# A third slot for the expert weight blocks, and one operand of the gate products moved to VectorE

## What was changed

Three edits. (1) From block 18 on the weight blocks use three slots in turn: the two of `ur` and a third, `u_third`, which lies in the space that the hidden values of a pass leave free; SyncE issues the load of block g+3 where it issued that of g+2. (2) Of the 144 quads, the low half of `oneB` is made by GpSimd for the first POOL_LOWS = 48 only, and for the 96 of the second pass by VectorE, right behind `oneA`. (3) The gathered values lead the rows by LEAD = 56, not 32, and from block 198 on 11/4 rows a block are added, not 5/2, so that ROWS1 is 231 and 281 rows are left to the output stage.

```diff
-ROW_LAG = 4
+LEAD = 56
+POOL_LOWS = (DENSE0 - GATE0) * QUADS_EACH
...
-    return early + late * 5 // 2
+    return early + late * 11 // 4
...
+    def u_slot(g):
+
+        return g % 2 if g < OWN0 else (g - OWN0) % 3
...
     def split_high(e, g):
-        e.wait_ge(sem(f"u_in_{g % 2}"), (g // 2 + 1) * 16)
+        e.wait_ge(sem(f"u_in_{u_slot(g)}"), u_loads(g) * 16)
...
+                    if g == DENSE0:
+                        e.wait_ge(sem(f"hid_out_{(g - 1) % 2}"), PK // 2 * 16)
...
             for n in quads_of(g):
-                if n + 2 < QUADS:
+                if n + 2 < POOL_LOWS:
                     operand_low(e, n + 2)
...
-                    if i < ACTS:
+                    if i < LEAD:
                         act_fetched(e, i)
...
+            if n >= POOL_LOWS:
+                e.wait_ge(sem("c_low"), n)
+                e.wait_ge(sem("c_plain"), n + 1)
+                nc.vector.tensor_tensor(oneB[:, n % 2, :, 1, :], plain[:, n % 2, :, :], wide(selT[:, 2, tok], 128),
+                                        ALU.mult).then_inc(sem("c_low"), 1)
...
-        if i + ACTS < PICKY * HK:
-            act_fetched(e, i + ACTS)
+        if i + LEAD < PICKY * HK:
+            act_fetched(e, i + LEAD)
...
             def block_in(g):
-                if g >= 2:
-                    sp.wait_ge(sem("u_lo"), g - 1)
+                if g == OWN0 + 2:
+                    sp.wait_ge(sem("keys_mm"), 3 * NQB)
+                elif g >= 2:
+                    sp.wait_ge(sem("u_lo"), g - 2 if g > OWN0 + 2 else g - 1)
...
             for g in range(NB):
-                if g + 2 < NB:
+                if g < OWN0:
                     block_in(g + 2)
+                if g == OWN0:
+                    block_in(g + 2)
+                if OWN0 <= g and g + 3 < NB:
+                    block_in(g + 3)
```

More of the change, by code:

```diff
@@ L256, in hymba_step_kernel @@
     hid = sb("hid", [128, 2, T])
+    cursor[0] = at_hid
+    hid_o = sb("hid_o", [128, 2, SP_T])
+    cursor[0] = at_hid
+    hid_f = sb("hid_f", [128, 2, TD])
+    u_third = sb("u_third", [128, D])
+    assert at_hid + 2 * T * 4 >= cursor[0]
+    cursor[0] = at_hid + 2 * T * 4
     at_sel = cursor[0]
@@ L1302, in h_bank, with u_of, u_loads, hid_of @@
         return (first(g) + k) % 4
+    def u_slot(g):
+        return g % 2 if g < OWN0 else (g - OWN0) % 3
+    def u_of(g):
+        return u_third[:, :] if u_slot(g) == 2 else ur[:, u_slot(g), :]
+    def u_loads(g):
+        return sum(1 for j in range(g + 1) if u_slot(j) == u_slot(g))
+    def hid_of(g):
+        return hid[:, g % 2, :] if g < OWN0 else hid_o[:, g % 2, :] if g < DENSE0 else hid_f[:, g % 2, :]
     def hidden_block(e, g):
@@ L1378, in split_high @@
     def split_high(e, g):
-        e.wait_ge(sem(f"u_in_{g % 2}"), (g // 2 + 1) * 16)
+        e.wait_ge(sem(f"u_in_{u_slot(g)}"), u_loads(g) * 16)
         need(e, "hidden", first(g - 1) if g >= 2 else 0)
-        nc.scalar.activation(uh[:, g % 2, :], ur[:, g % 2, :], ACT.Copy).then_inc(sem("u_hi"), 1)
+        nc.scalar.activation(uh[:, g % 2, :], u_of(g), ACT.Copy).then_inc(sem("u_hi"), 1)
     def quad_gates(n, part):
@@ L1440, in h_act @@
                     split_high(e, g + 2)
-                nc.scalar.activation(hid[:, g % 2, o:o + w], ps[:, h_bank(g, k), 0:w],
+                at = o - (SP_T if g >= DENSE0 else 0)
+                nc.scalar.activation(hid_of(g)[:, at:at + w], ps[:, h_bank(g, k), 0:w],
                                      ACT.Copy if g < NQB else ACT.Gelu_apprx_tanh).then_inc(sem("gelu"), 1)
@@ L1469, in split_low @@
         e.wait_ge(sem("u_hi"), g + 1)
-        nc.gpsimd.tensor_tensor(ul[:, g % 2, :], ur[:, g % 2, :], uh[:, g % 2, :].bitcast(F32), ALU.subtract).then_inc(sem("u_lo"), 1)
+        nc.gpsimd.tensor_tensor(ul[:, g % 2, :], u_of(g), uh[:, g % 2, :].bitcast(F32), ALU.subtract).then_inc(sem("u_lo"), 1)
     def dense_split_low(e, g):
@@ L1474, in dense_split_low @@
         e.wait_ge(sem("u_lo"), g)
-        nc.vector.tensor_tensor(ul[:, g % 2, :], ur[:, g % 2, :], uh[:, g % 2, :].bitcast(F32), ALU.subtract).then_inc(sem("u_lo"), 1)
+        nc.vector.tensor_tensor(ul[:, g % 2, :], u_of(g), uh[:, g % 2, :].bitcast(F32), ALU.subtract).then_inc(sem("u_lo"), 1)
     def operand_low(e, n):
@@ L1987, in block_in @@
             def block_in(g):
-                if g >= 2:
-                    sp.wait_ge(sem("u_lo"), g - 1)
+                if g == OWN0 + 2:
+                    sp.wait_ge(sem("keys_mm"), 3 * NQB)
+                elif g >= 2:
+                    sp.wait_ge(sem("u_lo"), g - 2 if g > OWN0 + 2 else g - 1)
                 if g < NQB:
-                    load(ur[:, g % 2, :].rearrange("p (c k) -> p c k", c=DC), wq[:, :, g * 128:(g + 1) * 128], f"u_in_{g % 2}")
+                    load(u_of(g).rearrange("p (c k) -> p c k", c=DC), wq[:, :, g * 128:(g + 1) * 128], f"u_in_{u_slot(g)}")
                 else:
-                    load(ur[:, g % 2, :], u_t[:, (g - NQB) % PK, :], f"u_in_{g % 2}")
+                    load(u_of(g), u_t[:, (g - NQB) % PK, :], f"u_in_{u_slot(g)}")
             for i, t in enumerate(ORD):
@@ L2039, in _ @@
                     if g < DENSE0:
-                        load(own_hidden(g - OWN0), hid[:, g % 2, 0:SP_T], f"hid_out_{g % 2}")
+                        load(own_hidden(g - OWN0), hid_of(g), f"hid_out_{g % 2}")
                     else:
-                        load(hid_d[g - DENSE0], hid[:, g % 2, SP_T:T], f"hid_out_{g % 2}")
+                        load(hid_d[g - DENSE0], hid_of(g), f"hid_out_{g % 2}")
                 if g == DENSE0 + 2:
```

## The program it belongs to

```python
q = (xt @ w_q).reshape(PEER_BLOCK, PEER_HEADS, 2, PEER_HALF)
s = jnp.einsum('thpc,hpnc->thpn', q, keys).astype(jnp.float32)
s1, i1 = lax.top_k(s[:, :, 0], PEER_TOPK)
s2, i2 = lax.top_k(s[:, :, 1], PEER_TOPK)
...
sc, pos = lax.top_k(cand, PEER_TOPK)
eidx = jnp.take_along_axis(cidx, pos, axis=-1)
gate = jax.nn.softmax(sc, axis=-1)
act = jax.nn.gelu(jnp.einsum('thkd,td->thk', e_u[eidx], xt).astype(jnp.float32))
w = (gate * act).astype(xt.dtype)
return jnp.einsum('thk,thkd->td', w, e_v[eidx])
```

## Baseline

| | us |
|---|---|
| median of 3 runs | 3797.48 (3795.67 to 3809.28) |
| the profiled execution | 3817.44 |
| its span | 3814.7 |
| mixing block and memory attention, query blocks | 0 to about 980 |
| first pass | about 980 to 1790 |
| second pass | about 1790 to 2803 |
| output stage | about 2803 to 3815 |

### Its profile

The page is one execution under the profiler, slowest core; times in us unless marked ns, Lnnn a source line. Parts: engine busy times, 40 slices in busy tenths (PEclk is TensorE's granted clock), DMA queues, the critical chain, the costliest instruction groups (busy, mean ns, idle before and its releaser), DMA issues. The chain is left out here.

```text
span 3814.7 us, 48962 instructions
## 1 busy us (share of the span) xinstructions
PE 3467.9 (91%) x18442; PEld 2882.4 (76%) x18442; DVE 2333.4 (61%) x4168; ACT 1125.3 (29%) x2180; POOL 1889.2 (50%) x1430
## 2 busy tenths in 40 slices
PE   7999999999999999999999988888888888888888
PEld 5666567799877777778899987888877676776676
DVE  3333223411699787477788645655567777877786
ACT  2222212211232323366666522222222222222222
POOL 0000001011344444476776556777758888888861
PEclk9999999999999999999999999999999999999999
DMA  5000130111233334356687888888888888899894
GB/s 212 0 0 0 65 144 31 42 43 38 92 127 133 128 129 133 127 157 181 186 237 236 240 271 277 272 274 269 272 284 304 306 304 300 309 316 311 300 350 157
DMA packets 396628, 720.88 MB, mean 189 GB/s; under 512 B 188192, under 2 KB 206120, under 8 KB 395368
## 3 DMA queue, kind: packets, MB, share of 16 engines
q1 hardware_dynamic: 158696, 411.44, 31.2%
q0 software_dynamic: 90112, 268.76, 21.2%
q10 hardware_dynamic: 147600, 37.75, 4.3%
HBM read 598.47 MB, written 120.34 MB: 188 GB/s over the span
## 5 line engine op out<-in xcount | busy, mean ns | idle before, releaser
L1323 PE MATMUL ps<-xdh,uh 128*128 128x288 f32 x2304 | 696.4, 302 | 91.8 <-issue 91.0
L1714 POOL DMA_INDIRECT own_act<-hidden_of_own_tokens,where x512 | 636.7, 1244 | 154.6 <-issue 153.5
L1323 PE MATMUL ps<-xdl,uh 128*128 128x288 f32 x2304 | 690.7, 300 | 0.0
L1323 PE MATMUL ps<-xdh,ul 128*128 128x288 f32 x2304 | 690.2, 300 | 0.0
L1470 POOL TENSOR_TENSOR ul<-ur,uh 128x1024 fp32r<-128x1024 f32 x144 | 364.2, 2529 | 566.2 <-ACT uh L1381 566.2
L1381 ACT ACTIVATE uh<-ur 128x1024 fp32r<-128x1024 f32 x272 | 287.9, 1059 | 1085.6 <-DMA ur<-u_t 678.1
L1323 PEld LDWEIGHTS ps<-xdh,uh 128*128 128x128 f32 x2304 | 444.9, 193 | 105.3 <-issue 103.8
L1323 PE MATMUL ps<-xoh,uh 128*128 128x512 f32 x1152 | 459.4, 399 | 41.5 <-issue 40.5
L1323 PE MATMUL ps<-xol,uh 128*128 128x512 f32 x1152 | 451.7, 392 | 0.0
L1323 PE MATMUL ps<-xoh,ul 128*128 128x512 f32 x1152 | 451.0, 392 | 0.0
L1323 PEld LDWEIGHTS ps<-xdl,uh 128*128 128x128 f32 x2304 | 444.7, 193 | 0.6
(11 more groups left out here) (270 smaller groups left out, 5911.4 us busy)
## 6 DMA issues: line engine op xcount, KB each, us to landing
ur<-u_t SPq DMA_DIRECT2D x256, 512.0 KB, 4.1
vr<-v_w SPq DMA_DIRECT2D x128, 512.0 KB, 5.4
gates<-gs ACTq DMA_DIRECT2D x9, 4096.0 KB, 28.4
hidden_after_gelu<-hid SPq DMA_DIRECT2D x128, 288.0 KB, 3.7
act_in<-hidden_after_gelu SPq DMA_DIRECT2D x128, 288.0 KB, 5.8
gate_in<-gates SPq DMA_DIRECT2D x128, 288.0 KB, 6.7
hidden_of_own_tokens<-hid SPq DMA_DIRECT2D x128, 256.0 KB, 2.2
ur<-wq SPq DMA_DIRECT2D x16, 512.0 KB, 4.2
```

Source lines behind the costliest of these rows:

```text
L1323: i = nc.tensor.matmul(ps[:, h_bank(g, k), 0:w], lhsT, rhs, start=(m == 0), stop=(m == len(parts) - 1))
L1714: e.indirect_dma_start(own_act[:, t, c:c + 1], None, hid_own, bass.IndirectOffsetOnAxis(ap=where[:, t, 1, c:c + 1], axis=0), element_offse ...
```

## Timing with the edit

Run time went down by 4.7%.

The changed kernel takes 3618.55 us (median of three runs, 3613.39 to 3629.89), 0.9526 of the time before with a 95% interval of [0.9479, 0.9572]. The forecast was 3650, the range 3595 to 3740. The profiled execution is at 3618.55 too, its span 3616.7, so between the two profiles 199 us went, where the sum said 147; 20 of the difference lie in the profiled execution of before, which stood that much above its median and which the prediction carried over.

What follows compares the result with a forecast made beforehand. Bounds by stage: ring of loads (first and late second pass), TensorE with VectorE close plus stores of gates (gated blocks), GpSimd's gathers (output stage). -52 - 10 - 30 + 0 - 55 = -147 takes 3797.48 to 3650 us, range 3595 to 3740.

Steps and rivals of the forecast that it cites:

- (1) First pass: First pass: third slot ends the waits for loads, 5.57 us a block, -52; two stores of gates there, -10.
- Rival C: First pass and gated blocks: loads land later when two are under way, so nothing is won there; 3742, chance 0.05.
- (2) Gated second pass: Second-pass blocks with gates: earlier loads win time lost beside stores; VectorE's added `oneB` stays covered by TensorE; -30.
- the bound of 37: Start of second pass: most to win from stores of gates, 54 blocks at 7.31 us against 432.35 in all.
- Rival B: Gated blocks: VectorE becomes the bound, `ul` stays slow and the stores' gaps aren't won back; 3701, chance 0.12.
- (3) Late second pass: Second pass from block 198: TensorE's gain is paid out in 17 more rows, GpSimd's gathers decide; 588 us, change 0.
- a sign of being wrong: Late second pass: much under 575 us or over 620 would show the prediction wrong.
- the 15 us for early `v_w` work and 20 for the last blocks: Late second pass: added to GpSimd's 553 us, for VectorE held by `v_w` and blocks whose rows the schedule omits.
- Rival A: Late second pass: gathers cost GpSimd the output stage's 1.594 us apiece as TensorE runs faster; +59, 3709, chance 0.18.
- (4) Output stage: Output stage: fewer rows with a value save 132 us, more rows without one cost 77; -55.
- D: Late pass and output stage: gathers don't suffer from VectorE, 1.24 us apiece throughout; 3538, chance 0.03.
- E: Rows 39 to 455: gathers meet VectorE's additions more often, 1.80 us apiece makes it slower; 3884, chance 0.04.

Runs made afterwards that it cites:

- e1: Kernel before with the third slot alone; old lead and rate, all low halves of `oneB` by GpSimd; ratio to before 0.9574.
- e2: Changed kernel with two slots and the old order of loads, the other edits kept; ratio to before 0.9908.
- e9: Kernel before, two slots, with ScalarE instead of SyncE issuing the stores of hidden values behind the gelu; ratio to before 0.9875.
- e11: Changed kernel with three slots, but each block's load issued as late as with two; ratio to before 0.9910.
- e5: Changed kernel with `oneB`'s low half made twice by VectorE, a drain between; ratio to before 0.9617.
- e3: Changed kernel with the second pass's low halves of `oneB` made by GpSimd again; ratio to before 0.9612.
- e6: Changed kernel with 3 rows a block from block 198 on, not 11/4; ratio to before 0.9531.
- e4: Changed kernel with the old lead of 32 and 5/2 rows a block; ratio to before 0.9588.
- e12: Changed kernel with VectorE's addition of a gathered row cut to 64 of its 1024 columns; ratio to before 0.9118.
- e10: Changed kernel with values leading by 168, gathered early, 3 rows a block from block 198, 9 of 20 late values dropped; ratio to before 0.9207.

## Looking back

### Why the prediction came out as it did, point by point

**(1) First pass: right.** -52 and -10 were predicted, 56 and 14 came, 5.59 us a block from 17 to 121 (581.3/104) where 5.57 was taken; by e1, e2, e9 and e11 the mechanism is shown, the place of the load behind a store that waits for a gelu. The prediction gave the slot itself the credit; e11 has the slot and wins nothing, and e9 wins this stage without it. Rival C falls, though its condition hardly arose here: loads issued 5.44 apart land in 3.8 us (median). In the gated blocks they do land later, 6.4 for 5.6 before, and TensorE stays busy all the same.

**(2) Gated second pass: mechanism right, term too small.** -30 of a possible 37 was taken, 33 + 11 = 44 came. All of the stores' gaps are won, at 7.31 us a block as the earlier trace rows showed; and the bound of 37 was too low, for it priced the five blocks 193 to 198, which carry no gates, at 7.31, and they take 32.3/5 = 6.46. VectorE is over 95% in the blocks with rows alone (98%; 344.56 of 388.42, 89%, over the stage). Rival B falls for this kernel, with e5 as the measure of how little it lacked. `ul` came out at 1.22, not 2.06, in all but the first of the gated blocks, as was reckoned. The rule of the Trainium skill cited there ("SBUF — State Buffer", "Who interferes with whom") agrees for this pair: with GpSimd's elementwise work gone, so is the long `ul`, and with it back (e3) `ul` is at 2.06 again where a `oneB` falls beside it.

**(3) Late second pass: the mechanism right, a term mis-sized.** Between the borders of the prediction (block 198 to the pass's end, 9 us after the last `ul`) 588 was reckoned and 569 measured, against 589; that is a little under the 575 named as a sign of being wrong. The mechanism is the one forecast, TensorE's gaps behind a `ul` behind a late row. The gathers' price held: (428.01 + 0.30 x 380)/380 = 1.43 us, 384 of them 548, where 553 stood. What was mis-sized are the 15 us for early `v_w` work and 20 for the last blocks, put on top as if GpSimd stood still in them: together 21 came. Rival A falls: its 1.594 apiece would have given 612. e6 and e4 show that the trade was seen rightly, 17 or 18 rows for 52 to 54 us of this stage.

**(4) Output stage: right, -63 for -55.** 450 gathers from 2670.68 to 3394 are 1.61 apiece (1.594 was taken). The rounds without values went faster than thought, 112/(541/124) = 25.7 us against 27.7: in these rounds TensorE is busy 123.97 of 124 us, so they are at its limit (112 products at the first pass's 0.2264 are 25.4), while the earlier trace rows had it at 81.26 of 88.40.

**The sum.** Every term erred to the same side, 4 + 4 + 14 + 20 + 8 = 50 us; the baseline, 20 us high in the profiled execution of before alone, took 20 of it back in the comparison of medians, which is luck: the prediction took the profiled execution of after to stand as far above its median. Rivals D and E are about what VectorE does to gathers. E is nowhere: no stretch of after is above 1.61 apiece, and 0.18 more was needed. D falls by e12: 0.10 and 0.27 us of a gather's price hang on the length of the additions. The rule of the Trainium skill named above, which would have borne D out had a gather's making of descriptors only written SBUF, doesn't help it: by the measurement the two do collide.

### What to carry to other kernels

A load in a queue that runs in order is issued when what stands ahead of it is done, so a third buffer pays only if the load is moved ahead of that wait (e11), and moving the wait to another engine pays as well, unless that engine's queue carries something large (e9). Look for the engine that idles in one stage and bounds a later one, and move work that has no deadline between them: 112 values more gathered early, with 18 rows moved behind them, gave another 3% (e10). A term that is put on top of a bound "for the edges" should be worked out from that bound engine's own idle time there.

### What the runs showed of the hardware

- A 288 KB store behind a 4 MB store on the same engine's queue held ScalarE for 14.4 to 18.6 us at its issue (e9).
- With no VectorE instruction beside it a gather of 128 rows or of 128 single values took 0.93 to 0.96 us; the longer ones, up to 4.04, all had one beside them (after and e12, behind block 198). Not each of those is longer: the 230 in e12's late pass take 1.08 on average, the one shown 1.58, and the `ul` beside it kept its 1.22. Where in a gather the collision falls, the rows don't show.
- On the same tiles a row's addition took 1.28 us with GpSimd at gathers alone (after) and 3.57 with two of its `oneB` beside it (e3); `ul` took 1.22 and, with a `oneB` beside it, 2.06.
